# Attention scores of two heads as two row tiles, with five PSUM banks for attention and one for the projections

### What is the reference?

```python
def _chunk_attention(q, k, v, q_g, k_g, rel_bias):      # 8 heads x 64
    q = _rmsnorm(q, q_g).reshape(B, nc, CHUNK, ATT_HEADS, ATT_HEAD_DIM)
    k = _rmsnorm(k, k_g).reshape(B, nc, CHUNK, ATT_HEADS, ATT_HEAD_DIM)
    ...
    # each chunk of 64 frames sees its own and the 8 chunks before it
    s = jnp.einsum('bcqhd,bckhd->bhcqk', q, k_band, preferred_element_type=jnp.float32) * scale
    s = s + _rel_bias_band(rel_bias).astype(jnp.float32)[None, :, None]
    s = jnp.where((key_chunk >= 0)[None, None, :, None, :], s, NEG_INF)
    p = jax.nn.softmax(s, axis=-1).astype(v.dtype)
    o = jnp.einsum('bhcqk,bckhd->bcqhd', p, v_band)
    return o.reshape(B, S, D_ATT)

# per layer
h = _rmsnorm(x, norm_mix_g[l])
proj = h @ w_in[l]                                       # q, k, v and the gated convolution
y_a = _chunk_attention(...)
y_b = _short_conv(bg, cg, xv, conv_w[l])
x = x + concatenate([_rmsnorm(y_a, ...), _rmsnorm(y_b, ...)]) @ w_out[l]
x = x + _memory_xattn(_rmsnorm(x, norm_xattn_g[l]), mem, ...)   # 4 heads x 128, 256 memory tokens
x = x + _moe(_rmsnorm(x, norm_ffn_g[l]), ...)                   # 32 experts, top 4
```

### What does the change do?

The scores step now treats a pair of heads: two matmuls that contract over 64 rows each, the even head on the upper 64 array rows and the odd head on the lower, straight from `qT`, into a PSUM area of 2.5 banks for the pair. The buffer `qz` and the step `stage` are gone. There are four buffers `p` in place of two, `X` has one bank in place of two, so each half of the output projection and of the transposed input takes its turn in it. ORDER is rewritten.

```diff
-ORDER = [("stage", 0, 0), ("norm_q", 0, 2), ("choose", 0, 3), ("values", 6, 1),
-         ("scores", 0, 0), ("project_b", 0, 1), ("turn_q", 0, 2), ("rank", 0, 3), ("turn_p", 7, 1), ("scores", 1, 0),
-         ("values", 7, 1), ("scores_x", 0, 2), ("norm_a", 0, 1), ("turn_p", 0, 0), ("project_b", 1, 1),
-         ("scale_a", 0, 1), ("weigh_x", 0, 2), ("values", 0, 0), ("turn_a", 0, 1), ("scores", 2, 0), ("turn_x", 0, 2),
-         ("stage", 1, 0),
-         ("project_a", 0, 1), ("turn_p", 1, 0), ("values_x", 0, 2), ("values", 1, 0), ("scores", 3, 0),
-         ("project_a", 1, 1), ("convolved", 0, 0), ("turn_p", 2, 0), ("project_x", 0, 2), ("values", 2, 0),
-         ("scores", 4, 0), ("turn_h", 0, 1), ("turn_p", 3, 0), ("project_x", 1, 2), ("square_r", 0, 2),
-         ("values", 3, 0), ("scores", 5, 0),
-         ("query", 0, 1), ("turn_p", 4, 0), ("turn_r", 0, 2), ("values", 4, 0), ("scores", 6, 0),
+ORDER = [("norm_q", 0, 2), ("choose", 0, 3), ("values", 6, 1),
+         ("scores", 0, 0), ("turn_q", 0, 2), ("rank", 0, 3), ("turn_p", 7, 1), ("values", 7, 1),
+         ("project_b", 0, 1), ("scores_x", 0, 2), ("norm_a", 0, 1), ("turn_p", 0, 0),
+         ("scale_a", 0, 1), ("weigh_x", 0, 2), ("values", 0, 0), ("turn_a", 0, 1), ("scores", 1, 0), ("turn_x", 0, 2),
+         ("project_a", 0, 1), ("turn_p", 1, 0), ("values_x", 0, 2), ("values", 1, 0),
+         ("project_b", 1, 1), ("project_a", 1, 1), ("convolved", 0, 0), ("turn_p", 2, 0), ("project_x", 0, 2),
+         ("values", 2, 0), ("scores", 2, 0), ("turn_h", 0, 1), ("turn_p", 3, 0), ("project_x", 1, 2), ("turn_h", 1, 1),
+         ("square_r", 0, 2), ("values", 3, 0),
+         ("query", 0, 1), ("turn_p", 4, 0), ("turn_r", 0, 2), ("values", 4, 0), ("scores", 3, 0),
          ("query", 1, 1), ("mean_q", 0, 1), ("turn_p", 5, 0), ("route", 0, 2), ("values", 5, 0), ("turn_p", 6, 0),
-         ("scores", 7, 0), ("scale_r", 0, 2)]
+         ("scale_r", 0, 2)]
...
-    qz = s.put("qz", [P, HEADS, P])
-    p = [s.put(f"p{b}", [P, WINDOW]) for b in range(2)]
+    p = [s.put(f"p{b}", [P, WINDOW]) for b in range(4)]
...
-    att = psum("b_att", [P, 2048])
-    ps, ptp, po = att[:, 0:WINDOW], att[:, 1024:1024 + WINDOW], att[:, 1024 + WINDOW:1024 + WINDOW + P]
-    X = psum("b_x", [P, 1024])
+    att = psum("b_att", [P, 2560])
+    ps = [att[:, odd * WINDOW:(odd + 1) * WINDOW] for odd in range(2)]
+    ptp, po = att[:, 1536:1536 + WINDOW], att[:, 1536 + WINDOW:1536 + WINDOW + P]
+    X = psum("b_x", [P, 512])
...
-        def scores(h, tile):
-            if tile.first and h == 0:
+        def scores(pair, tile):
+
+            if tile.first and pair == 0:
                 keep_busy(Y[:, 512:1024], 7)
-            if h % 4 == 0:
-                pe.wait_ge(qz_v, part(tile, h // 4))
-            heads_upto(pe, sc_v, tile, h)
-            for a, b in spans(0, tile.bands * P):
-                key = (tile.t - (tile.bands - 1)) * P + a
-                last = nc.tensor.matmul(ps[:, a:b], qz[:, h, :], m.kT[:, h // 2, bass.ds(key, b - a)],
+            heads_upto(pe, sc_v, tile, 2 * pair)
+            n = tile.bands * P
+            key = (tile.t - (tile.bands - 1)) * P
+            even, odd = spans(0, n), spans(WINDOW, n)
+
+            def some(head, at, to):
+                own, first = slice(head * HEAD, (head + 1) * HEAD), key - head * WINDOW
+                return nc.tensor.matmul(att[:, at:to], m.qT[own, pair, rows(tile)], m.kT[own, pair, first + at:first + to],
                                         start=True, stop=True)
-            last.then_inc(sc_mm, 1)
+
+            some(0, *even[0])
+            if even[1:]:
+                some(1, *odd[0]).then_inc(odd_mm, 1)
+                some(1, *odd[1])
+                pe.wait_ge(odd_mm, (tile.t - BAND_TILES + 1) * PAIRS + pair + 1)
+                some(0, *even[1]).then_inc(sc_mm, 2)
+            else:
+                for at, to in odd:
+                    last = some(1, at, to)
+                last.then_inc(sc_mm, 2)
...
-            after(pe, qxT_a if c else qxn_v, tile)
+            if c:
+                pe.wait_ge(x2_v, part(tile, 0))
+            else:
+                after(pe, qxT_a, tile)
...
         def turn_h(i, tile):
-            pe.wait_ge(x2_v, part(tile, 1))
-            for k in range(KD):
-                last = nc.tensor.transpose(X[:, k * P:(k + 1) * P], xa[:, k * P:(k + 1) * P], m.ident[:])
+            if i:
+                pe.wait_ge(hT_v, tile.n)
+            else:
+                pe.wait_ge(x2_v, part(tile, 1))
+            for k in range(4):
+                last = nc.tensor.transpose(X[:, k * P:(k + 1) * P], xa[:, (4 * i + k) * P:(4 * i + k + 1) * P], m.ident[:])
             last.then_inc(th_mm, 1)
...
     @block.scalar
     def _(act):
-        def scores(h, tile):
+        def scores(pair, tile):
+            for h in (2 * pair, 2 * pair + 1):
+                exp(h, tile)
...
     @block.vector
-        def scores(h, tile):
+        def scores(pair, tile):
+            for h in (2 * pair, 2 * pair + 1):
+                most(h, tile)
```

More of the change, by code:

```diff
@@ L682, in phase_b @@
     px = s.put("px", [P, XH, MEM])
+    w_r = s.put("w_r", [P, KD, E])
+    b_r = s.put("b_r", [P, E])
     sqq = yaT[:].rearrange("p k t -> p (k t)")
@@ L696, in phase_b @@
     pxT = s.put("pxT", [P, 2 * XH, P])
-    w_r = s.put("w_r", [P, KD, E])
-    b_r = s.put("b_r", [P, E])
     neg_half = s.put("neg_half", [P, XH])
@@ L732, in phase_b @@
         sem(x) for x in ("sc_mm", "sc_v", "ex_a", "at_mm", "pt_a", "av_mm", "o_v"))
-    qz_v = sem("qz_v")
+    odd_mm = sem("odd_mm")
     yb_p, x_in, x2_in = sem("yb_p"), sem("bx_in"), sem("x2_in")
@@ L804, in load_x @@
                 sp.wait_ge(x2_in, tile.m * 16)
-                sp.wait_ge(th_mm, tile.m)
+                sp.wait_ge(th_mm, 2 * tile.m)
                 sp.wait_ge(sq2_a, tile.m)
@@ L809, in load_x @@
                 sp.wait_ge(sc_mm, HEADS * TILES)
-                sp.wait_ge(qz_v, 2 * TILES)
                 sp.wait_ge(yb_p, TILES)
@@ L859, in _ @@
         nc.clear_and_free_semaphores(m.done_sems)
-        nc.gpsimd.memset(qz[:], 0.0).then_inc(zeroed, 1)
         nc.gpsimd.memset(neg_half[:], -0.5).then_inc(consts, 1)
@@ L867, in _ @@
         nc.gpsimd.memset(xb[:], 0.0).then_inc(zeroed, 1)
-        pool.wait_ge(zeroed, 2)
+        pool.wait_ge(zeroed, 1)
         for b in range(PAD // P):
@@ L951, in turn_p @@
             for j in range(tile.bands):
-                last = nc.tensor.transpose(ptp[:, j * P:(j + 1) * P], p[h % 2][:, j * P:(j + 1) * P], m.ident[:])
+                last = nc.tensor.transpose(ptp[:, j * P:(j + 1) * P], p[h % 4][:, j * P:(j + 1) * P], m.ident[:])
             last.then_inc(at_mm, 1)
@@ L978, in project_b @@
             pe.wait_ge(w_in[0], 16)
-            after(pe, qxT_a if c else qxn_v, tile)
+            if c:
+                pe.wait_ge(x2_v, part(tile, 0))
+            else:
+                after(pe, qxT_a, tile)
             for k in range(CS):
-                nc.tensor.matmul(X[:, c * 512:(c + 1) * 512], ybs[:, k, :], w_out[:, CS + k, c * 512:(c + 1) * 512],
+                nc.tensor.matmul(X[:], ybs[:, k, :], w_out[:, CS + k, c * 512:(c + 1) * 512],
                                  start=(k == 0), stop=False)
@@ L987, in project_a @@
             for k in range(CS):
-                last = nc.tensor.matmul(X[:, c * 512:(c + 1) * 512], yaT[:, k, :], w_out[:, k, c * 512:(c + 1) * 512],
+                last = nc.tensor.matmul(X[:], yaT[:, k, :], w_out[:, k, c * 512:(c + 1) * 512],
                                         start=False, stop=(k == CS - 1))
@@ L1002, in query @@
             for k in range(i * KD // 2, (i + 1) * KD // 2):
-                last = nc.tensor.matmul(X[:, 0:D_X], hT[:, k, :], w_xq[:, k, :], start=(k == 0), stop=(k == KD - 1))
+                last = nc.tensor.matmul(X[:], hT[:, k, :], w_xq[:, k, :], start=(k == 0), stop=(k == KD - 1))
             if i:
@@ L1011, in turn_q @@
             for h in range(XH):
-                last = nc.tensor.transpose(X[:, 512 + h * P:512 + (h + 1) * P], qxn[:, h * XD:(h + 1) * XD], m.ident[:])
+                last = nc.tensor.transpose(X[:, h * P:(h + 1) * P], qxn[:, h * XD:(h + 1) * XD], m.ident[:])
             last.then_inc(tq_mm, 1)
@@ L1107, in _, with exp @@
     def _(act):
-        def scores(h, tile):
+        def scores(pair, tile):
+            for h in (2 * pair, 2 * pair + 1):
+                exp(h, tile)
+        def exp(h, tile):
             act.wait_ge(sc_v, nth(tile, h))
-            pb = p[h % 2][:, 0:tile.bands * P]
+            pb = p[h % 4][:, 0:tile.bands * P]
             nc.scalar.activation(pb, pb, ACT.Exp, bias=nm[:, h:h + 1], accum_out=rs[:, h:h + 1]).then_inc(ex_a, 1)
@@ L1124, in turn_h @@
         def turn_h(i, tile):
-            act.wait_ge(th_mm, tile.n)
+            if i == 0:
+                return
+            act.wait_ge(th_mm, part(tile, 1))
             for k in range(KD // 2, KD):
```

(25 more changed lines are left out.)

### What did one profiled run look like?

How to read it: one execution, slowest core, us unless ns; L and a number is a source line. 1 busy time by engine, 2 the same in 40 slices (tenths; PEclk the granted TensorE clock), 3 DMA queues, 4 the chain that set the end, 5 groups by cost and what they waited for, 6 DMA issues and landing times.

```text
span 2509.6 us, 59838 instructions
## 1 busy us (share of the span) xinstructions
PE 2386.8 (95%) x24540; PEld 2050.3 (82%) x24541; DVE 926.2 (37%) x2551; ACT 588.7 (23%) x1425; POOL 268.6 (11%) x328
## 2 busy tenths in 40 slices
PE   7999998899999879999999999999999999999997
PEld 4768775455555549999999999999999999999996
DVE  1323232344444334455445443443343332222221
ACT  2112111233443312332232222212211121111111
POOL 0000001011111120111111111110111000001100
PEclk9999999999999989999999999999999999999998
DMA  8500003200011637999999988888887776766530
GB/s 314 63 14 17 0 1 148 90 34 35 35 41 37 193 109 276 367 371 369 370 379 353 342 293 299 298 295 283 275 273 266 254 255 223 228 224 225 195 123 16
DMA packets 240034, 500.68 MB, mean 200 GB/s; under 512 B 16760, under 2 KB 19344, under 8 KB 239904
## 3 DMA queue, kind: packets, MB, share of 16 engines
q1 hardware_dynamic: 223568, 452.90, 50.2%
q0 software_dynamic: 16336, 45.83, 8.8%
HBM read 461.07 MB, written 33.42 MB: 197 GB/s over the span
## 4 chain that ended last, share of the span: by engine, by line
PE 75%; issue 2%; DVE 2%; ACT 1%; DMA 1%; POOL 0%; DVEq 0%; ACTq 0%; SPq 0%; POOLq 0%
PE c_gu L1568 38%; PE c_gu L1588 19%; PE b_x L988 2%; PE b_x L1003 2%; PE b_att L944 2%; PE c_y L1534 2%; PE c_tr L1527 2%; PE b_y L1045 2%; PE b_x L981 1%; PE b_att L961 1%; DMA w_out_sb<-in_w_out 1%; PE b_att L952 1%; PE b_y L1019 1%; PE b_y L1037 1%; ACT px L1144 0%
## 5 line engine op out<-in xcount | busy, mean ns | idle before, releaser
L1568 PE MATMUL c_gu<-xT,w 128*64 128x96 f32 (+12 forms) x12544 | 965.9, 273 | 33.6 <-issue 31.9
L1568 PEld LDWEIGHTS c_gu<-xT,w 128*64 128x64 f32 (+1 forms) x12544 | 952.8, 157 | 43.1 <-issue 42.3
L1588 PE MATMUL c_gu<-aT,w 128*64 128x96 f32 (+12 forms) x6272 | 486.7, 272 | 1.4 <-issue 1.3
L1588 PEld LDWEIGHTS c_gu<-aT,w 128*64 128x64 f32 (+1 forms) x6272 | 470.5, 153 | 9.3 <-issue 7.6
L1705 ACT ACTIVATE sg<-g 128x256 f32<-128x256 f32 x256 | 106.8, 417 | 866.7 <-DVE g L1747 866.7
L1732 DVE TENSOR_SCALAR y<-c_y,cur 128x512 f32<-128x512 f32 x128 | 93.0, 747 | 543.0 <-PE c_y L1534 541.5
L1747 DVE TENSOR_SCALAR g<-c_gu,bg 128x256 f32<-128x256 f32 x256 | 123.5, 483 | 360.9 <-PE c_gu L1568 357.5
L1710 ACT ACTIVATE yT<-c_gu,bd 128x256 f32<-128x256 f32 x256 | 121.4, 474 | 329.3 <-PE c_gu L1588 329.3
L388 PE MATMUL a_cv<-hT,w_in_sb 128*128 128x128 f32 x1536 | 175.9, 277 | 1.3 <-DVE hT L547 1.3
L388 PEld LDWEIGHTS a_cv<-hT,w_in_sb 128*128 128x128 f32 x1536 | 174.6, 194 | 1.7 <-DVE hT L547 1.7
L124 POOL DMA_INDIRECT xg<-h_rows,idx x66 | 63.9, 968 | 797.1 <-PE c_tr L1527 429.5
(11 more groups left out here) (274 smaller groups left out, 1773.0 us busy)
## 6 DMA issues: line engine op xcount, KB each, us to landing
w<-in_w_gate_up SPq DMA_DIRECT2D x128, 2048.0 KB, 10.2
w<-in_w_down SPq DMA_DIRECT2D x64, 2048.0 KB
xin<-in_x SPq DMA_DIRECT2D x16, 512.0 KB, 3.7
w_in_sb<-in_w_in SPq DMA_DIRECT2D x1, 6144.0 KB, 18.2
w_xkv_sb<-in_w_xkv SPq DMA_DIRECT2D x2, 2048.0 KB, 13.8
w_in_sb<-in_w_in SPq DMA_DIRECT2D x1, 4096.0 KB, 30.2
w_out_sb<-in_w_out SPq DMA_DIRECT2D x1, 4096.0 KB, 25.6
xin<-xin SPq DMA_DIRECT2D x8, 512.0 KB, 2.9
```

The source lines that it names most:

```text
L1568: last = nc.tensor.matmul(gup[at:at + m_, j % 4, half * UNIT:half * UNIT + n], w[i][:, k, c + 2 * at + half:c + 2 * (at + m_):2], xT[:, k, ...
L1588: last = nc.tensor.matmul(gup[at:at + m_, i % 4, 0:n], w[s_][:, k, c + at:c + at + m_], aT[:, k, 0:n], start=(k == 0), stop=(k == FS - 1))
```

### What were the times without the change?

| what | value |
|---|---|
| median of three runs | 2513.02 us |
| the profiled execution | 2511.19 us, its span 2509.6 us |
| TensorE matmuls busy | 2386.8 us, 95% of the span |
| VectorE busy | 926.2 us, 37% |
| ScalarE busy | 588.7 us, 23% |
| TensorE busy from 520 to 720 us | 190.17 of 200 us, granted clock 1.00 |
| scores of the attention, matmuls (L944) | 66.6 us busy, 192 records or more, in four shapes |

### Did it help?

Slower: a run takes 2.5% more time than it did.

The changed kernel takes 2574.45 us (median of four runs, 2572.76 to 2576.81) where the kernel before takes 2512.07 us on the same chip: 62 us slower, ratio 1.0249 with a 95% interval of 1.0231 to 1.0267. The profiled execution has a span of 2575.2 us, against 2509.6 us before: 65.6 us more. The middle stage is longer than the 725 us given ahead of the prediction: in the kernel before the last scores stand at 827 us, and the experts' first transposes begin at 927.03 us.

The account below looks back on a forecast made before the run. TensorE was taken as the attention stage's limit: its own time plus gaps the new order opens. About 34 us gain against some 52 us loss gave plus 18 us: 2531 us, range 2508 to 2554 us.

Parts of the forecast that it names:

- Gaps: Attention stage, TensorE waits before values of heads 6, 7, 0 and from split transposes: 8 us per full tile, some 52 us.
- staging wait: Attention stage: TensorE's wait for the staged queries, 5.5 us, was to go.
- Scores of a pair: Scores step: with row tiles side by side a pair costs one head's 1.25 us over five tiles; 29 us estimated saved.
- The bet on the other side: ScalarE's and VectorE's chains run earlier, gaps come to only 20 us: about 2499 us; faster overall given 0.14.
- row tiles that don't overlap: Scores step: if the two row tiles of a pair don't overlap, about 2560 us; no separate chance given.

### Why the direction was right and the size wrong

**Main cause.** The kernel became 62 us slower (2574.5 against 2512.1 us) because the new order took away the work that hid ScalarE's copies of the probabilities: a half-projection of 3.6 us between the transposes and the values step of head 0, another ahead of the transposes of head 7, and one head's scores between those and their values step. It also put the exponentials of both heads of a pair ahead of the copy for head 7. TensorE then stood idle 4.2 and 2.9 us in each full cycle, and behind these gaps it ran for a while at the lower clock. With one half-projection put back between the transposes and the values step of head 0, and nothing else changed, the kernel took 2527.3 us; with both gaps shut by order alone 2508.7 us, ratio 0.9983 (0.9967 to 0.9999) to the kernel before. And the kernel before, with only the two half-projections moved and no row tiles, took 2568.1 us.

**Gaps: right.** The prediction was 0.8, 3.4, about 4.1 and 0.5 us per full cycle before the values of heads 6, 7 and 0 and before the query projection. The trace has 0.78, 2.94, 4.17 and 0.55 us. It took their lengths from the chain of VectorE and ScalarE work that has to pass before the copy of the probabilities, and the operations of that chain kept their lengths: from the end of the cross scores to the values of head 0 it was 4.75 us before and 4.72 us after. Over the stage the prediction has 52 us of gaps less 5.5 us of staging wait, net 46.5 us; measured are 41.5 us (waits of 86.1 us against 44.6 us).

**Clock: the step that was missing.** The prediction priced the rows behind the gaps at the length they had before, though the same text put gaps of 3.4 and 4.1 us ahead of them; slower rows were not in its sum at all. In the stretch of 20.4 us that holds both gaps the granted clock was 0.67, a mixture of 2.4 and 1.2 GHz; a half-projection took 5.68 us instead of 3.60, a pair's scores 3.00 us instead of 1.75. With the gaps filled by matmuls that nobody reads the kernel took 2544.3 us instead of 2574.5, for more work, with a granted clock of 1.00 in that part. Of these 30 us about 25 lie in this stage. The fills are 44 us of matmuls there (76.8 us busy on their line instead of 32.9), and TensorE's idle time fell by only 37.4 us (95.5 to 58.1 us), so they also cost some 7 us. Without them TensorE is busy 464.5 us in the stage, where the changed kernel had 496.4 us: an estimate of 32 us for the lower clock. The Trainium skill, TensorE: Matmul & The Clock Gate, section "HAM oscillation — how this bites in real kernels", says that idle gaps between bursts of matmuls bring the engine back to half clock each time, and that the next burst then starts slow. The trace agrees: in the changed kernel long rows stand behind the gaps of 2.9 and 4.2 us, and none behind a single gap of 0.5 to 0.8 us.

**Scores of a pair: mis-sized.** The prediction had a pair of heads cost what one head costs, 1.25 us over five tiles, and 29 us saved in all. A pair cost 1.75 us. From step to step (start of the scores to start of what follows) two heads took 2 x 1.18 us before and a pair 1.68 us after, so that a pair saves 0.7 us, not 1.25 us: 11 us over the sixteen five-tile pairs, where 1.25 us each would make 20 us. Over the stage, TensorE's 464.5 us without slow rows and fills are 14 us less than the 478.4 us before the change, where 29 us had been counted. About half of the 0.50 us above 1.25 us is the order within the pair: with its four pieces in another order, so that the wait which keeps the two heads apart in their shared PSUM bank comes later than what it waits for, a pair took 1.51 us. Where the band has four tiles and the pair has no such wait, it took 1.14 us, where one head took 1.02 to 1.13 us (first line the kernel with both gaps shut by order, second the kernel before):

```profile
578.31 1.14 PE L944 MATMUL b_att<-kT,qT 64*128 64x512 f32 x6
574.28 1.13 PE L944 MATMUL b_att<-kT,qz 128*128 128x512 f32 x2
```

There the two row tiles overlap nearly fully. The Trainium skill, TensorEngine Tiling (Array Packing), section "Gotcha 1: PSUM Pressure", says that row tiles can't use one PSUM bank at the same time and that software has to order them; here the ordering is part of what the five-tile pair pays for; no run left it out.

**The sum.** The forecast was 18 us of loss; between the profiled spans it is 65.6 us. Of the 47.6 us between them some 32 are the clock, 15 the smaller saving and 6 the experts' stage (below); the idle time came out 5 us smaller.

**The bet on the other side.** That less queued work would shrink the gaps to 20 us in all did not happen: head 0's gap came out 0.1 us longer than forecast. The price of row tiles that don't overlap, 2560 us, stands near the measured time by luck and for another reason, as the four-tile rows show.

**What stays open.** About 6 us of the 65.6 lie in the experts' stage. The first expert's matmuls begin after a wait of 5.2 us instead of 1.4 us, for which the profile shows no releaser, and they take 6.20 us instead of 4.04 us (first line the changed kernel, second the kernel before):

```profile
996.14 6.20 PE L1585 MATMUL c_gu<-xT,w 128*128 128x136 f32 x32 [5.21 <-issue]
932.75 4.04 PE L1568 MATMUL c_gu<-xT,w 128*128 128x136 f32 x32 [1.43 <-ACT xT L1690]
```

The kernel before with its half-projections moved shows the wait too (4.95 us), the kernel with the filled gaps doesn't (1.38 us). No run was made for it.

### What carries over to other kernels?

When a reordering takes a long independent step away from between a producer and its consumer on the busiest engine, work out the gap from the chain of the other engines, and then add what the gap does to the clock: here 8.9 us of waits per full cycle brought another 4.2 to 6.5 us in slower rows. A cheap test for this is to fill the gap with matmuls nobody reads: if the kernel gets faster, the clock was part of the loss. Judge a local saving (row tiles) and the order that comes with it apart from each other: here the order cost some 65 us, and the same change with the steps in another order took 2508.7 us, a few us less than the kernel before.

### What did the runs show of the hardware that was not expected?

- Float32 matmuls over 64 rows, on different row tiles and in different PSUM banks, overlap almost fully: 1.14 us for a pair of heads with 512 columns each against 1.02 to 1.13 us for one head over 128 rows.
- A gap of 2.95 us is followed by rows at the lower clock: with no gap of 4 us near it, the cross scores behind it took 3.64 us instead of 1.9. Single gaps up to 0.8 us were not, nor was the pair of 0.48 and 1.11 us in a cycle of the kernel before. But shorter gaps close to each other were: in the kernel with both gaps shut by order, early in the stage where bands are short, gaps of 0.48, 0.57 and 1.80 us stand one after the other, and the scores of a pair behind them take 2.08 us instead of 1.14 us; a cycle later gaps of 0.48, 0.68 and 1.27 us are followed by scores of 2.70 us instead of 1.75 us. Whether the last gap alone would do it, no run shows. That kernel's timeline of TensorE:

```profile
527.75 0.52 PE L962 MATMUL b_att<-ident,p 128*128 128x128 f32 x3 [0.48 <-DVE o L1233]
528.84 0.57 PE L971 MATMUL b_att<-v,pt 128*64 128x64 f32 x12 [0.57 <-ACT pt L1136]
529.34 0.66 PE L1028 MATMUL b_x<-ident,oxT 128*128 128x128 f32 x4
531.79 0.88 PE L962 MATMUL b_att<-ident,p 128*128 128x128 f32 x3 [1.80 <-DVE o L1233]
...
533.17 2.08 PE L944 MATMUL b_att<-kT,qT 64*128 64x512 f32 x6
```

- A wait between matmuls of one engine, for one of its own earlier matmuls, has a price: where it sits just ahead of the last piece, that piece's weight load comes 0.31 us late. With the pieces in an order in which the awaited one is done earlier, the pause is gone and the step takes 1.51 us instead of 1.75 us. How much of the 0.24 us the new order of the pieces gives by itself, no run shows.
